# All loads in one stream: 185 weight blocks and the side loads of an 8-core encoder kernel

## What was changed

All loads that GpSimd issued, and their waits, go into SP's stream, each ahead of a certain weight unit (`loads`). The write of the position bias to its scratch tensor goes in 8 parts (2 heads each), ahead of units of the recurrence; the reading of it, which was three copies in a row at the fifth column group of the first FFN, goes in four copies ahead of the units of column groups 4 to 7. ScalarE's small loads are issued ahead of its first split, the constants behind it. GpSimd's DMA scratch is set to 1024 bytes, and raw gets 7 buffers in place of 5, WH and WL 7 places in place of 6. In the second FFN, VectorE makes the low part of all units but the first three. `keep_clock` gets more matmuls in the attention. The lower-bound work and some splits change their order.

```diff
-BATCH_WARM = [0, 0, 3, 0]
+BATCH_WARM = [6, 3, 3, 3]
-RAW = 5
+RAW = 7
-RING = 6
+RING = 7
...
-        n = when.index(min(when))
+        n = min(range(len(when)), key=lambda m: when[m] - 2 * (m >= RING + EXTRA))
...
     n = WEIGHT_NO[u] - WEIGHT_NO[("in", 1, 0, 0)]
-    return n < 3 or n >= 12 and n % 4 == 3
+    return n < 3
...
-    after(("oa", 1, 1, 1), 4)
+    after(("oa", 1, 1, 1), 1)
...
-            after(("in", layer, j, t), 6 if layer == 0 and s < 3 else after_in)
+            after(("in", layer, j, t), [0, 6, 6][s] if layer == 0 and s < 3 else after_in)
...
+        def lower_bounds(sp, g):
+            if g == 0:
+                sp.wait_ge(c_lb, 6)
+                for j in range(2):
+                    sp.dma_start(lb_dram.ap()[j].rearrange("(h p) -> h p", p=P), lrow[:, j, :]).then_inc(c_lbs, 16)
+                sp.wait_ge(c_lbs, 32)
+            else:
+                sp.wait_ge(f_gate, g * 9)
+            for j, to in enumerate((lbB, omB)):
+                sp.dma_start(to[:, :], bass.AP(lb_dram, j * D + g * GW, [[0, P], [1, GW]])).then_inc(c_lbB, 16)
+
+        VECTORS_BEFORE = [("x", t, 0, "i") for t in I_TILES[3:]] + [("q", 1, 0), ("q", 1, 1)]
+
+        def bias_vectors(sp, part):
+            n = BH // len(VECTORS_BEFORE)
+            heads = slice(n * part, n * (part + 1))
+            sp.wait_ge(c_vec_s, 1)
+            rows = brow[heads, :].rearrange("h (o v) -> h o v", o=1).broadcast_to([n, P, VEC_W])
+            sp.dma_start(bias_dram.ap()[heads], rows).then_inc(c_vec_o, 16)
...
+        def rows_used(sp, i):
+            for t in range(2 if i < 2 else 1):
+                sp.wait_ge(n_y[i][t], 2)
+
+        def bias_by_key(sp, to, w, at, heads):
+            src = bass.AP(bias_dram, heads.start * P * VEC_W + at,
+                          [[VEC_W - 1, P], [P * VEC_W, heads.stop - heads.start], [1, w]])
+            sp.dma_start(BF[:, heads, to:to + w], src).then_inc(a_bf, 16)
+
+        def loads(sp, u):
+            if u == ("x", F_TILES[2], 0, "f"):
+                lower_bounds(sp, 0)
+            if u == ("x", I_TILES[6], 0, "i"):
+                lower_bounds(sp, 1)
+            if u in VECTORS_BEFORE:
+                bias_vectors(sp, VECTORS_BEFORE.index(u))
+            if u == ("oa", 1, 2):
+                sp.wait_ge(h_st, NG * HIST - 4)
+                gain_row(sp, 0)
+            if u == ("oa", 1, 3):
+                sp.wait_ge(h_st, NG * HIST - 2)
+                sp.dma_start(R[0][:, :], A["res0"]).then_inc(r_load, 16)
+            if u == ("in", 0, 0, 0):
+                sp.wait_ge(h_tri, NG * HIST)
+                bias_row(sp, 0)
+            if u == ("in", 0, 0, 1):
+                sp.wait_ge(h_st, NG * HIST)
+                sp.dma_start(R[1][0:SIDE, :], A["res1"]).then_inc(r_load, 16)
+            if u == ("in", 0, 4, 0):
+                rows_used(sp, 0)
+                bias_by_key(sp, 0, OWN, OWN + CHUNK - 1, slice(0, BH // 2))
+            if u == ("in", 0, 5, 0):
+                bias_by_key(sp, 0, OWN, OWN + CHUNK - 1, slice(BH // 2, BH))
+            if u == ("in", 0, 6, 0):
+                bias_by_key(sp, OWN, CHUNK, OWN - 1, slice(0, BH))
+            if u == ("in", 0, 7, 0):
+                bias_by_key(sp, OWN + CHUNK, META, NEAR_W + OWN - 1, slice(0, BH))
+                sp.dma_start(sinkB[:, :], over_rows("sinks", 0, BH)).then_inc(a_bf, 16)
+                sp.dma_start(far[:, :], A["far"]).then_inc(a_bf, 16)
+                gain_row(sp, 1)
+            if u == ("in", 0, 8, 0):
+                bias_row(sp, 1)
+            if u == ("in", 1, 0, 0):
+                rows_used(sp, 1)
+                gain_row(sp, 2)
+            if u == ("in", 1, 0, 2):
+                bias_row(sp, 2)
+            if u == ("in", 1, 5, 0):
+                rows_used(sp, 2)
+                gain_row(sp, 3)
+            if u == ("in", 1, 6, 0):
+                bias_row(sp, 3)
+
         def stream(sp):
             for n, u in enumerate(UNITS):
+                loads(sp, u)
...
         def mixer_scalar(act):
-            split_hi(act, "start")
-
-            act.dma_start(const[:, :], A["const"]).then_inc(c_load, 16)
+            act.dma_start(lrow[:, 0, :], A["lb_logits"]).then_inc(c_load, 16)
+            act.dma_start(lrow[:, 1, :], A["lb_logits"]).then_inc(c_load, 16)
             act.dma_start(tab[:, :], A["table"]).then_inc(c_load, 16)
             act.dma_start(hot[:, :], A["onehot"]).then_inc(c_load, 16)
-            act.dma_start(lrow[:, 0, :], A["lb_logits"]).then_inc(c_load, 16)
             act.dma_start(gnB[:, :], over_rows("gnorm", 0, P)).then_inc(c_load, 16)
-            act.dma_start(lrow[:, 1, :], A["lb_logits"]).then_inc(c_load, 16)
+            split_hi(act, "start")
+
+            act.dma_start(const[:, :], A["const"]).then_inc(c_row, 16)
...
+                if layer == 0 and s == 1:
+
+                    split_lo(dve, ("oa", 1, 1, 1))
                 if s > 0:
                     hidden(s - 1)
-                if layer == 0 and s == 1:
-
-                    split_lo(dve, ("oa", 1, 1, 1))
...
             product(pe, ("qb", 1), XH[0], XL[0], P, bank[1][:, :], between={1: lambda: k_turn(1, 6), 2: first_scores})
+            keep_clock(ident, const[:, 0:WARM_W], bank[3], BATCH_WARM[0])
             turn(0)
             pe.wait_ge(a_lg, 1)
             q_turn(1, 6)
+            keep_clock(ident, const[:, 0:WARM_W], bank[3], BATCH_WARM[1])
             values(0)
...
-            for point in [("queries", 2), ("kv", 1)]:
+            for point in [("queries", 0), ("queries", 1), ("queries", 2), ("kv", 1)]:
                 split_pool(pool, point)
...
-    nc = bass.Bass("TRN2", target_bir_lowering=False)
+    nc = bass.Bass("TRN2", target_bir_lowering=False, dynamic_dma_scratch_size=1024)
```

More of the change, by code:

```diff
@@ new lines, in trunk, with gain_row @@
+        VECTORS_BEFORE = [("x", t, 0, "i") for t in I_TILES[3:]] + [("q", 1, 0), ("q", 1, 1)]
[5 more added lines that the diff above has]
+            sp.dma_start(bias_dram.ap()[heads], rows).then_inc(c_vec_o, 16)
+        def gain_row(sp, i):
+            sp.dma_start(gainB[:, :], over_rows("ln_gain", i * D, D)).then_inc(row_load[i], 16)
@@ new lines, in bias_row @@
+        def bias_row(sp, i):
+            sp.dma_start(biasB[:, :], over_rows("ln_bias", i * D, D)).then_inc(row_load[i], 16)
+        def rows_used(sp, i):
[5 more added lines that the diff above has]
+            sp.dma_start(BF[:, heads, to:to + w], src).then_inc(a_bf, 16)
@@ L578, in trunk @@
             sem(x) for x in ("c_ms", "c_lb", "c_lbs", "c_lbB", "c_vec", "c_vec_s", "c_vec_o"))
-        N_LOAD = 16 * 6
+        N_LOAD = 16 * 5
         def over_rows(name, at, n):
@@ L715, in mixer_tensor @@
                     pe.wait_ge(c_load, N_LOAD)
+                    pe.wait_ge(c_row, 16)
                     nc.tensor.matmul(bank[7][0:BH, 0:VEC_W], tab[:, :], hot[:, :], start=True, stop=True)\
@@ L853, in mixer_scalar @@
                     nc.scalar.activation(to[0:n, :], mix_bank(part, g, t), ACT.Silu).then_inc(qg_silu, 1)
-                    split_hi(act, (part, g, t))
-                    if g == 0 and k == 1:
+                    if g == 0 and k == 2:
                         act.wait_ge(c_lb, 1)
                         nc.scalar.activation(lrow[:, 3, :], lrow[:, 2, :], ACT.Exp).then_inc(c_lb, 1)
+                    split_hi(act, (part, g, t))
                     if g > 0 and k == 0:
@@ L909, in mixer_scalar @@
                 if g == 0:
+                    act.wait_ge(c_row, 16)
                     nc.scalar.activation(later_r[:, :], later, ACT.Copy)
@@ L1060, in out_vector @@
                 if g == 0 and t == 0:
-                    dve.wait_ge(c_vec_o, 16)
+                    dve.wait_ge(c_vec_o, 16 * len(VECTORS_BEFORE))
                 if g > 0:
@@ L1125, in mixer_vector @@
                 for k, (part, t) in enumerate([("q", 0), ("q", 1), ("g", 0), ("g", 1)]):
+                    if g == 0 and k == 2:
+                        lower_bound(dve)
                     split_lo(dve, (part, g, t))
-                    if g == 0 and k == 1:
-                        lower_bound(dve)
                     if g == 0 and k == 3:
@@ L1176, in mixer_gpsimd @@
             nc.gpsimd.memset(seg(PB)[:, :, KEYS:SEG], 0.0).then_inc(pads, 1)
[L1178 to L1182, removed]
             for g in range(NG):
[L1184 to L1187, removed]
                 if g > 0:
@@ L1209, in mixer_gpsimd @@
                     nc.gpsimd.tensor_tensor(f, f, lbB[0:n, :], ALU.add).then_inc(f_gate, 1)
-                if g == 0:
-                    pool.wait_ge(c_vec_s, 1)
-                    pool.dma_start(bias_dram.ap(), bias_rows).then_inc(c_vec_o, 16)
         OA = [[0, 1], [3, 7]]
@@ L1831, in attn_scalar @@
             keys_turned(0, 5)
-            act.wait_ge(a_bf, 16 * 5)
+            act.wait_ge(a_bf, 16 * 6)
             for b in range(2):
@@ L1860, in bias_mask @@
         def bias_mask(dve, i):
-            dve.wait_ge(a_bf, 16 * 5)
```

(15 more changed lines are left out.)

## What the kernel has to compute

```python
for layer in range(2):
    if layer == 0:
        mix = hgrn2_mixer(h, w_in_a[0], lb_all[0], gnorm_a[0], w_out_a[0])   # w_in: 1024 x 4096
    else:
        mix = swa_sink_mixer(h, w_q_b[0], k_sh, v_sh, sinks_b[0], w_out_b[0],
                             bias_meta, bias_band, band_mask)                # 16 heads, bias by position
    h = layer_norm(ALPHA * h + mix, ln_gain[layer, 0], ln_bias[layer, 0])
    h = layer_norm(ALPHA * h + swiglu(h, w_ffn_in[layer], w_ffn_out[layer]), # 1024 x 5632, 2816 x 1024
                   ln_gain[layer, 1], ln_bias[layer, 1])
    if layer == 0:
        k_sh, v_sh = split(h @ w_kv)
```

## Baseline

| | before |
|---|---|
| time, median of 3 runs (lowest, highest) | 728.24 us (725.63, 732.16) |
| the profiled execution's own time | 730.72 us |
| its span, slowest core (1) | 729.1 us |
| spans of the 8 cores | 712.8 to 729.1 us |
| TensorE matmul busy | 688.2 us (94%) |
| VectorE, ScalarE, GpSimd busy | 455.5, 357.1, 151.2 us |
| bytes moved, mean rate | 129.54 MB, 178 GB/s |
| SP's queue (weights), share of 16 DMA engines | 116.73 MB, 47.4% |
| GpSimd's queue | 11.62 MB, 9.7% |

### One profiled run, no edit

How to read it: one execution, slowest core, us unless ns; L and a number is a source line. 1 busy time by engine, 2 the same in 40 slices (tenths; PEclk the granted TensorE clock), 3 DMA queues, 4 the chain that set the end, 5 groups by cost and what they waited for, 6 DMA issues and landing times.

```text
span 729.1 us, 10851 instructions; the slowest of 8 cores (712.8 to 729.1 us)
## 1 busy us (share of the span) xinstructions
PE 688.2 (94%) x3418; PEld 552.4 (76%) x3418; DVE 455.5 (62%) x590; ACT 357.1 (49%) x521; POOL 151.2 (21%) x107
## 2 busy tenths in 40 slices
PE   6999999999999999999977999999999789899995
PEld 4677878887787778887754999889977677777774
DVE  3541387764520578747855487677675345899994
ACT  4541365546242656545524354554345644666860
POOL 0055520000254500001130000000005621244440
PEclk9999999999999999999988999999999769999999
DMA  7971389724441422256488397556617556799960
GB/s 222 276 194 46 117 133 156 182 89 125 141 151 45 131 75 85 72 178 205 160 212 283 104 310 250 189 194 219 222 59 189 214 190 219 226 273 323 366 252 29
DMA packets 35735, 129.54 MB, mean 178 GB/s; under 512 B 4080, under 2 KB 4288, under 8 KB 35680
## 3 DMA queue, kind: packets, MB, share of 16 engines
q1 hardware_dynamic: 32256, 116.73, 47.4%
q0 software_dynamic: 3008, 11.62, 9.7%
q10 hardware_dynamic: 416, 0.50, 0.2%
HBM read 124.50 MB, written 4.33 MB: 177 GB/s over the span
## 4 chain that ended last, share of the span: by engine, by line
PE 81%; DMA 6%; DVE 5%; ACT 3%; issue 3%; DVEq 0%; SPq 0%; ACTq 0%
PE bank L568 15%; PE bank L570 15%; PE bank L569 15%; PE bank L1383 8%; DMA raw<-in_weights 5%; PE bank L1486 4%; PE bank L1487 4%; PE bank L1488 4%; PE bank L1384 4%; DVE WL L539 3%; ACT WH L530 2%; PE bank L786 2%; PE bank L645 2%; DMA R<-in_weights 1%; PE bank L790 1%
## 5 line engine op out<-in xcount | busy, mean ns | idle before, releaser
L539 DVE TENSOR_TENSOR WL<-raw,WH 128x1024 fp32r<-128x1024 f32 x142 | 183.0, 1332 | 70.4 <-ACT WH L530 70.2
L530 ACT ACTIVATE WH<-raw 128x1024 fp32r<-128x1024 f32 x157 | 157.3, 1050 | 25.6 <-DMA raw<-in_weights 22.3
L568 PE MATMUL bank<-WH,XB 128*128 128x512 f32 (+1 forms) x280 | 113.0, 403 | 7.9 <-DVE WL L539 6.4
L570 PE MATMUL bank<-WH,XB 128*128 128x512 f32 (+1 forms) x280 | 110.1, 393 | 0.0
L569 PE MATMUL bank<-WL,XB 128*128 128x512 f32 (+1 forms) x280 | 110.1, 393 | 0.0
L568 PE MATMUL bank<-WH,XRH 128*128 128x512 f32 x224 | 90.3, 403 | 0.6 <-DVE WL L539 0.6
L569 PE MATMUL bank<-WL,XRH 128*128 128x512 f32 x224 | 88.8, 397 | 0.0
L570 PE MATMUL bank<-WH,XRL 128*128 128x512 f32 x224 | 88.8, 396 | 0.0
L539 DVE TENSOR_TENSOR XRL<-raw,XRH 128x1024 fp32r<-128x1024 f32 x28 | 37.6, 1348 | 80.9 <-ACT XRH L530 80.9
L1383 PE MATMUL bank<-XB,WH 128*128 128x416 f32 x288 | 87.3, 368 | 0.0
L1384 PE MATMUL bank<-XB,WL 128*128 128x208 f32 x288 | 74.3, 258 | 0.0
(11 more groups left out here) (213 smaller groups left out, 1091.1 us busy)
## 6 DMA issues: line engine op xcount, KB each, us to landing
raw<-in_weights SPq DMA_DIRECT2D x157, 512.0 KB, 5.7
raw<-in_hist SPq DMA_DIRECT2D x28, 512.0 KB, 5.3
bias_raw<-in_weights SPq DMA_DIRECT2D x15, 512.0 KB, 12.4
out_raw<-in_weights SPq DMA_DIRECT2D x8, 512.0 KB, 12.3
bias_scratch<-AO POOLq DMA_DIRECT2D x1, 3712.0 KB, 41.6
R<-in_weights SPq DMA_DIRECT2D x6, 512.0 KB, 10.8
side_raw<-in_weights SPq DMA_DIRECT2D x6, 512.0 KB, 12.0
gainB<-in_ln_gain POOLq DMA_DIRECT2D x4, 512.0 KB, 5.9
```

The costliest lines, as they stand in the source:

```text
L530: nc.scalar.activation(hi, raw_of(u), ACT.Copy).then_inc(hi_done, 1)
L539: nc.vector.tensor_tensor(lo, raw_of(u), hi.bitcast(F32), ALU.subtract)\
L568: nc.tensor.matmul(to, sh, wh, start=one, stop=False)
L570: m = nc.tensor.matmul(to, sl, wh, start=False, stop=end)
```

## Forecast, written ahead of the run

TensorE was taken to set the time, full nearly everywhere except three stretches. Gains of 9 to 10 us, 4 us and zero summed to -13 to -14 us, giving 715 us, range 705 to 727 us.

## On the chip

The kernel now needs 8.3% more time.

The changed kernel takes 789.02 us (787.25 to 791.09, 4 runs) against 728.92 us before: a ratio of 1.0826, 95% interval 1.0769 to 1.0882, so it is 8% slower. The slowest core of the profiled execution spans 784.6 us.

The account below looks back on a forecast made before the run.

Parts of the forecast that it names:

- The way to the other side: Second FFN: a side load in SP's stream waits for its semaphore, holding weights; two holds of about 8 us give 740 us.
- Start of the first FFN: First FFN's start: spread position-bias copies and more raw buffers filled beforehand remove 9 to 10 of TensorE's 10.6 us idle.
- Attention: Attention, 7.0 us idle at clock 0.70: six unread matmuls keep TensorE at work; ScalarE and VectorE chain still binds; 4 us gained.
- Second FFN: Second FFN, counted at zero: ten more low parts cost VectorE 12 us; about as much returns from its slowest subtractions.

## Review

### Why the prediction was wrong

The prediction was 715 us from three stretches: 9 to 10 us gained at the start of the first FFN, 4 us in the attention, nothing in the second FFN. On the slowest cores all three gained, and more than forecast; the time was lost in a stretch that the sum did not contain.

- **The main cause.** The change writes the position bias to its scratch tensor in HBM in eight parts of two heads, in the stream in which SP issues the weight loads, during the recurrence. The two heads of a part lie in two neighbouring partitions of SBUF, the on-chip memory, and such a part moved at about 26 GB/s, so that its 464 KB took 18 us, and the next weight load could not even be issued for 14.6 to 17.5 us. Six such holds made the recurrence 282.3 us long between its first and last gate matmul (the product that needs the log gates of a history tile), against 209.5 us before: +72.8 us, more than the +55.5 us of the whole span. With the same bytes cut so that each part has all 16 heads, the stretch was 209.9 us and the kernel 717.0 us. With the two heads of a part 8 partitions apart it was 223.6 us, and 280.2 us when only the places written to were moved apart. With the parts alone put into the kernel before, that kernel took 822.6 us in place of 730.5.
- **The step that failed** is the choice of stretches: "what the change can win lies in three stretches". The sum priced the reading of the bias, which was cut into pieces, and gave the writing no term at all, though it was cut too and put ahead of weights; a slowdown of over 1% got a chance of 0.06. Before, GpSimd issued the write as one of 3.7 MB from its own queue; it took 41.6 us, and SP issued four history loads in 12 us beside it. In SP's stream a load stands behind a part, and what it costs goes by the cut: 18 us for a part and a load with two neighbouring heads, 4.6 us with all 16. Parts of two heads from GpSimd's queue were not tried.
- **The way to the other side** was named as a side load in SP's stream that waits for its semaphore and holds all weights behind it, put in the second FFN, at 16 us. (Its 740 us is not what the terms give: 728 and 16 make 744, and 731 with the forecast gains.) The queue was right. The large holds were transfers, not waits, and stood in the recurrence. A wait of the kind named did come too, but at the start of the kernel: SP waited 14.9 us for the lower bounds of the gates, the first history load behind it was issued at 41.5 us in place of 31.2, TensorE stood 4.6 us for it, and the start grew by 6.5 us on the slowest core (3.9 us on the average core). The sum had no term for the start either.
- **Start of the first FFN**, forecast at -9 to -10 us: from the first norm to the first wide matmul (the first that takes both token tiles together) 50.1 us became 38.3 us, -11.8, on the slowest cores, and -7.6 us on the average core. TensorE idles 3.4 us there, at a clock of 1.00, and the copies that read the bias are issued at 457 to 499 us, from just before the wide part on into it, which kept its 162.9 us. The idle time went where the prediction had it; whether the spread copies or the two more raw buffers did it was not tried apart.
- **Attention**, forecast at -4 us: 55.4 us became 46.9 us, -8.5. The forecast had the chain of ScalarE and VectorE bind once the clock is held. It binds less than that: with TensorE's clock at 0.96 (632 to 680 us after) in place of 0.70 (560 to 600 us before; both are means between its two levels, 1.2 and 2.4 GHz) most transposes of the probabilities take 0.27 us instead of 0.42 and most pairs of value matmuls 0.39 instead of 0.63, and these stood in the chain. Two cores of the kernel before say the same: where their clock was 0.91 and 0.96 over 560 to 600 us, the stretch took 47.8 and 45.8 us without the change.
- **Second FFN**, forecast at 0: 100.2 us became 96.6 us, -3.6. Thirteen low parts (the subtractions that make WL) moved from GpSimd to VectorE there, not ten. All 13 of VectorE's subtractions that were slow there before, up to 3.6 us, ran beside one of GpSimd's; after, with none of GpSimd's there, the slowest took 1.23 us, and VectorE's busy time in the stretch fell from 87.6 to 77.7 us in spite of the added parts. Whether that or the fuller buffers shortened the stretch was not tried apart.

With the parts cut so that each has all 16 heads the kernel took 717.0 us, close to the forecast of 715, but in part by luck: on the slowest cores the three gains came to 22.5 us, not 13 to 14, and a start that was 8.2 us longer took the rest back.

The Trainium skill bears on this in two places. The Trainium skill's "DMA: Bandwidth & Descriptors", section "Why a DMA increments its semaphore by 16 and not by 1", says that a copy goes to the largest number of engines, at most 16, that divides the slowest dimension of both its sides; the traces agree, with 1.8 to 2.1 packets in flight for parts of 2 heads and 3.3 to 3.6 for parts of 4. That alone doesn't explain the time, since parts of 4 heads moved at no more than the 26 GB/s of parts of 2.

The Trainium skill's "SBUF — State Buffer", section "Door 1: The DMA port swizzle", says that four neighbouring partitions share one DMA port, and from its 16 ports of 32 bytes at 850 MHz one port would give 27 GB/s, an estimate from that page. This case agrees: 24 to 28 GB/s from two or four neighbours, and 45 to 48 GB/s, somewhat less than twice one port, from two partitions that lie 8 apart.

### What to carry to other kernels

Before a copy is cut into pieces, ask which partitions one piece reads: here a cut along the partitions left two neighbours and 26 GB/s a part, while a cut along the other dimension kept all 16 and left the recurrence at 209.9 us, as before the change. A side transfer put into the stream that feeds the kernel has to be priced by its duration there, as the loads behind it were held even where no semaphore was waited for. A wait that moves into that stream with it has a price too: find the time at which its value is ready, and what stands behind it. And a sum over a change needs a term for every part of the diff that moves bytes, also for one that lies in a stretch where TensorE was full before.

### What the runs showed of the hardware that was not expected

- SP ran only a little ahead of slow transfers: behind the first 464 KB part of the bias write (two neighbouring heads, 18 to 20 us) the next load was still issued in 0.33 us, but with a second part queued behind a moving one the instruction that issues the next load took 14.6 to 17.5 us.
- Doubling the heads of a part, and with them the packets in flight (from about 2 to 3.5), did not raise its rate: it stayed at 26 GB/s, as the mean packet went from 125-148 ns to 232-263 ns. Putting the two heads of a part 8 partitions apart took the mean packet to 80-82 ns.
- Sixteen neighbouring partitions, which in groups of four at 26 GB/s each would give about 105 GB/s (an estimate from the parts of 4 heads), gave 115 to 133 GB/s by the packets' spans, though 103 GB/s by the 4.6 us from one part to the next. Which of the two is the limit was not tried apart.
- In the second FFN before, each of VectorE's 13 slow subtractions (2.3 to 3.6 us) ended 1.1 us after the end of a subtraction of GpSimd that ran beside it; the others of the same size took 1.2 us.
